# Attention and cross heads one block ahead, first K and q from undivided x, mask tables added as four 64 by 64 tiles at a time

### Which function is being tuned?

```python
h = rmsnorm(x, norm_g)                                    # x (4, 4096, 1024)
(q, k, v, g_attn, u_conv, g_conv, q_cross, g_cross, merge) = split(h @ w_in)
a = sliding_window_attention(q, k, v, pos, sinks)         # 8 heads of 64, 2 kv heads, window 128, ALiBi, blocks of 128
y_attn = (a * silu(g_attn)) @ w_o_attn
c = conformer_conv(u_conv, ...)                           # GLU, depthwise conv of width 31, layernorm, silu
y_conv = (c * silu(g_conv)) @ w_pw + b_pw
m = memory_cross_attention(q_cross, rmsnorm(mem, mem_norm_g), w_mem_kv)   # 4 heads, 256 memory tokens
y_cross = (m * silu(g_cross)) @ w_o_cross
gates = sigmoid(merge)                                    # 3 gates of 1024
x = x + (gates[0] * y_attn + gates[1] * y_conv + gates[2] * y_cross) @ w_out
return rmsnorm(x, final_norm_g)
```

### What was edited?

K and q of groups 0 and 1 are projected from x times its gain, and divided by the norm when they leave PSUM; V, the halo and the gates come after them. Scores, and the cross scores, are issued one block ahead of the block whose sums and products run, with two sets of tiles for the exponentials. The mask tables go through four 64 by 64 quarters of the identity instead of one of 128 by 128, with the second table's halves swapped. Squares have tiles of their own for a whole group. GLU and conv gates of group 0 move behind block 15, memory K and V to blocks 13 to 15, five merge items behind the cross heads. The last four rows take their factor on ScalarE and leave by another queue, the last in two halves. Weights and x are laid out in other pieces.

```diff
@@ tensor engine @@
+            def raw_k_and_stats(bi, kb, sb):
+
+                banks.open(e, ("ss", bi), sb, "rln", 1 if bi == 0 else 3)
+                banks.open(e, ("k", bi), kb, "k", bi + 1)
+                for kc in range(KC):
+                    e.wait_ge(S("xg"), 8 * bi + kc + 1)
+                    if bi == 0 and kc == 0:
+                        e.wait_ge(S("w_k"), 16)
...
                     else:
-                        ins = e.matmul(bank(b, 0, hi - lo), lhsT=ones_bf, rhs=sq[kc % 2][:, lo:hi],
+                        e.wait_ge(S("sqP"), kc + 1)
...
                     for g in range(2):
-                        b = banks.open(e, ("s", B, kcb, g), 2 * kcb + g, "exp", 4 * B + 2 * kcb + g + 1)
-                        e.matmul(bank(b), lhsT=ident, rhs=table[:, g, :], start=True, stop=False)
+                        banks.open(e, ("s", B, kcb, g), 2 * kcb + g, "exp", 4 * B + 2 * kcb + g + 1)
+
+                    for g in range(2):
+                        for r in (0, 64):
+                            o = (r + 64 * g) % 128
+                            e.matmul(bank(2 * kcb + g)[o:o + 64, :], lhsT=ident[r:r + 64, r:r + 64],
+                                     rhs=table[r:r + 64, g, :], start=True, stop=False, tile_position=(r, o))
                 for kcb in range(2):
...
             e.wait_ge(S("ones"), 1)
-            stats(0, [(0, 0, 128), (1, 128, 640)])
-            k_unit(0)
-            v_unit(0)
-            halo_unit()
-            for c in range(4):
-                q_unit(0, c)
+            raw_k_and_stats(0, 6, 0)
+            for c, b in ((0, 7), (1, 1), (2, 2)):
+                raw_q(0, c, b)
+            raw_q(0, 3, 3)
+            halo_stats(0)
+            v_unit(0, 4)
+            halo_unit(5)
+            scores(0)
+            scores(1)
             for c in range(4):
                 ga_unit(0, c)
-
-            for B in range(4 * NTG):
+            attend(0)
+            scores(2)
+            attend(1)
+            scores(3)
+            attend(2)
+            attend(3)
+
+            raw_k_and_stats(1, 0, 1)
+            for c, b in ((0, 2), (1, 3), (2, 6), (3, 7)):
+                raw_q(1, c, b)
+            scores(4)
+            v_unit(1, 6)
+
+            for B in range(4, 16):
                 tg, bl = B // 4, B % 4
...
+                if bl == 0:
+                    if B == 4:
+                        scores(5)
...
+                    else:
                         mem_stats()
-                elif tg < 3 and bl == 1:
+                        ga_unit(3, 0)
+                        scores(13)
                     for c in range(1, 4):
+                        ga_unit(tg, c)
+                    turn[0] = 1
+                    attend(B)
+                elif bl == 1:
+                    scores(B + 1)
+                    if n < NTG:
+                        k_unit(n)
+                        v_unit(n, side())
+                    else:
+                        for hd in range(4):
+                            mem_k(hd)
+                    attend(B)
+                elif bl == 2:
+                    scores(B + 1)
+                    if n < NTG:
+                        q_unit(n, 0)
+                        q_unit(n, 1)
+                    else:
+                        mem_v(0)
+                    attend(B)
+                else:
+                    if n < NTG:
+                        q_unit(n, 2)
+                        q_unit(n, 3)
+                        attend(B)
+                        scores(B + 1)
+                    else:
+                        mem_v(1)
+                        for c in range(4):
+                            glu_halo(c)
+                        attend(B)
+
+            turn[0] = 2
+            for c in range(4):
+                glu(0, c)
+            for c in range(4):
+                gc_unit(0, c)
...
                 ln_stats(tg)
+                if nx == NTG:
+                    cross_scores(0)
...
+            for H in range(16):
                 tg, hd = H // 4, H % 4
-                cross_scores(H)
-                if H > 0:
-                    cross_attend(H - 1)
-                if tg + 1 < NTG:
+                if H == 14:
+                    merge_item(0)
+                if H + 1 < 16:
+                    cross_scores(H + 1)
...
+                cross_attend(H)
+
+            for n in range(1, len(order)):
                 tg, c, i = order[n]
                 merge_item(n)
...
@@ scalar engine @@
-                        if B > 0 and kcb == 0 and g == 0:
-                            e.wait_ge(*banks.full(("o", B - 1)))
+                        if B > 1 and kcb == 0 and g == 0:
+                            e.wait_ge(*banks.full(("o", B - 2)))
                         e.wait_ge(*banks.full(("s", B, kcb, g)))
-                        act(expT[g][kcb], bank(2 * kcb + g), AF.Exp, scale=0.125).then_inc(S("exp"), 1)
+                        act(expT[B % 2][g][kcb], bank(2 * kcb + g), AF.Exp, scale=0.125).then_inc(S("exp"), 1)
...
@@ vector engine @@
+            def raw(bi, p):
+
...
+                for kc in range(k0, k1):
+                    ts(xg[:, kc, :], xs[bi][:, kc, :], col(C_GX + kc), ALU.mult).then_inc(S("xg"), 1)
...
+            def q_scaled(bi, c):
+                e.wait_ge(*banks.full(("q", bi, c)))
+                tt(qT[bi][:, c, :], bank(banks.place["q", bi, c][0]), rstd[bi][:, 0:TG], ALU.mult).then_inc(S("q"), 1)
...
@@ gpsimd @@
                 for kc in range(KC):
-                    n = 8 * (bi - 1) + kc
-                    e.wait_ge(S("xs%d_%d" % (sl, kc)), 16 * (bi // 2 + 1))
-                    if kc >= 2:
-                        e.wait_ge(S("sq_used"), 7 * bi + kc - 1)
-                    elif bi >= 2:
-                        e.wait_ge(*banks.full(("ss", bi - 1, 0)))
-                    tt(sq[kc % 2][:, 0:512], xs[sl][:, kc, 0:512], xs[sl][:, kc, 0:512], ALU.mult).then_inc(S("sqP"), 1)
+                    e.wait_ge(S("x%d_%d" % (bi, piece_of[bi][kc])), 16)
+                    tt(sqx[bi][:, kc, :], xs[bi % 2][:, kc, :], xs[bi % 2][:, kc, :], ALU.mult).then_inc(S("sqP"), 1)
...
-            e.wait_ge(S("xs0_3"), 16)
-            load("w_kv", w_kv, wkv_d)
-            e.wait_ge(S("xs0_7"), 16)
-            load("w_q", w_q, win_d[0])
-            e.wait_ge(S("w_q"), 16)
-            load("w_ga", w_ga, win_d[1])
+            e.wait_ge(S("x0_2"), 16)
+            for c in range(4):
+                load("w_q%d" % c, w_q[:, c], win_d[0][:, c])
+            load("w_v", w_v, wv_d)
+            for c in range(4):
+                load("w_ga%d" % c, w_ga[:, c], win_d[1][:, c])
             e.wait_ge(S("E32"), 3)
...
@@ sync, the last rows @@
+            for t in range(12, 15):
+                e.wait_ge(S("row"), t + 1)
+                e.dma_start(out=out_d[t * 128:(t + 1) * 128, :], in_=zbuf[t]).then_inc(S("out4"), 16)
+            e.wait_ge(S("rowB"), 1)
+            e.dma_start(out=out_d[15 * 128:, TG:], in_=zbuf[15][:, TG:]).then_inc(S("out4"), 16)
+            e.wait_ge(S("rowA"), 1)
+            e.dma_start(out=out_d[15 * 128:, 0:TG], in_=zbuf[15][:, 0:TG]).then_inc(S("out4"), 16)
```

More of the change, by code:

```diff
@@ L175, in view @@
         return A.view(R0 + off, shape, dtype)
-    mw = [view(s * SLAB, [KC, 512], BF) for s in range(5)]
+    mw = [view(s * SLAB, [4, KC, 128], BF) for s in range(5)]
     tm = [view(54784 + 6144, [TG], F32), view(40960, [TG], F32), view(43008, [TG], F32)]
@@ L227, in build_program @@
     vtok = A.alloc([17, 128], BF)
-    expT = [[A.alloc([512], BF) for _ in range(2)] for _ in range(2)]
+    expT = [[[A.alloc([512], BF) for _ in range(2)] for _ in range(2)] for _ in range(2)]
     bias_prev = A.alloc([2, 512], BF)
@@ L234, in build_program @@
     tmul = A.alloc([512], F32)
-    sq = [A.alloc([640], BF) for _ in range(2)]
     rstd = [A.alloc([640], F32), A.alloc([512], F32)]
     memn = A.alloc([KC, 256], BF)
[L238 to L241, removed]
+    assert A.cur <= R0 + XS, (A.cur - R0, XS)
+    A.cur = R0 + XS
+    xs = [A.alloc([KC, TG], F32)]
+    xh = A.alloc([KC, HALO], F32)
+    xs.append(A.alloc([KC, TG], F32))
+    xg = A.view(gA_off + 8192, [KC, TG], BF)
+    sqx = [hT[1], hT[1], hT[2], hT[3]]
+    sqh = A.view(hT_off + 2 * SLAB, [KC, HALO], BF)
+    rm = rstd[0][:, 0:256]
     A.cur = R0 + XS + 20480
@@ L245, in build_program @@
     dtmp = [A.alloc([128], F32) for _ in range(4)]
-    blocks = [(0, 640), (640, 1152), (1152, 1664), (1664, 2176)]
+    pieces = [[(0, 2), (2, 4), (4, 6), (6, 7), (7, 8)]] + [[(0, 2), (2, 4), (4, 6), (6, 8)]] * 3
+    piece_of = [[next(i for i, (a, b) in enumerate(ps) if a <= kc < b) for kc in range(KC)] for ps in pieces]
     inv_sqrt_d = 1.0 / math.sqrt(128.0)
@@ L261, in build_program, with H_AT, merge_banks, z_banks @@
             zview("h", 2, 0), zview("h", 2, 1), zview("c", 0), zview("x", 0)]
+    zg = zview("x", 3)
     def v3(a):
         return a.rearrange("p (a b) -> p a b", a=4)
[L267 to L273, removed]
```

(192 more changed lines are left out.)

498 lines of the change are left out of this document (227 added, 271 removed).

### Where does the old version spend its time?

One profiled execution on the slowest core, in us unless ns is written; L12 is line 12 of the kernel. 1 busy time (PEld: TensorE's weight loads), 2 busy tenths in 40 slices (PEclk: granted clock), 3 DMA queues, 4 the chain that ended last, 5 costly groups with the idle time before them and its releaser, 6 DMA issues.

```text
span 777.4 us, 10917 instructions; the slowest of 8 cores (775.5 to 777.4 us)
## 1 busy us (share of the span) xinstructions
PE 672.3 (86%) x3536; PEld 287.7 (37%) x3536; DVE 319.5 (41%) x495; ACT 305.9 (39%) x478; POOL 113.4 (15%) x150
## 2 busy tenths in 40 slices
PE   2586787899778499998799888999999999999984
PEld 0232232343323144443344333444444444444431
DVE  5814353443323145545433334334444444444434
ACT  4032252535566155655667674222222222222212
POOL 1324304100000000000200002111222222222212
PEclk9897898899899699999999999999999999999998
DMA  8686700180023822231199402901102200221112
GB/s 184 98 269 79 140 1 1 31 132 1 1 59 65 159 58 51 65 94 50 27 161 166 81 0 43 121 22 60 55 28 75 88 35 37 96 106 55 54 56 109
DMA packets 27702, 58.54 MB, mean 75 GB/s; under 512 B 3584, under 2 KB 17152, under 8 KB 25600
## 3 DMA queue, kind: packets, MB, share of 16 engines
q0 software_dynamic: 8912, 29.89, 21.2%
q1 hardware_dynamic: 18736, 27.95, 12.9%
HBM read 62.09 MB, written 8.39 MB: 91 GB/s over the span
## 4 chain that ended last, share of the span: by engine, by line
PE 65%; ACT 12%; DVE 7%; issue 7%; DMA 4%; POOL 2%; SPq 1%; DVEq 0%; ACTq 0%; POOLq 0%
PE psum L300 38%; PE psum L508 10%; ACT arena L636 8%; PE psum L523 7%; ACT L636 4%; DVE arena L842 4%; PE psum L447 3%; DVE arena L850 2%; DMA arena<-arena 2%; POOL arena L1147 2%; SPq L1289 1%; DMA arena<-xT 1%; DMA arena<-wkv 1%; PE psum L366 1%; PE psum L380 1%
## 5 line engine op out<-in xcount | busy, mean ns | idle before, releaser
L300 PE MATMUL psum<-arena 128*128 128x512 bf16 x1696 | 407.0, 388 | 38.0 <-ACT arena L636 24.4
L300 PEld LDWEIGHTS psum<-arena 128*128 128x128 bf16 x1696 | 164.8, 99 | 258.8 <-issue 78.3
L636 ACT ACTIVATE arena<-psum 128x512 bf16<-128x512 f32 (+1 forms) x260 | 145.2, 595 | 194.6 <-PE psum L300 178.7
L842 DVE TENSOR_TENSOR arena<-psum,arena 128x512 f32<-128x512 f32 (+2 forms) x132 | 99.8, 756 | 156.4 <-PE psum L508 58.2
L636 ACT ACTIVATE arena<-arena 128x512 f32<-128x512 f32 (+5 forms) x102 | 74.6, 732 | 146.9 <-DVE arena L842 137.8
L1147 POOL TENSOR_TENSOR arena<-arena 128x512 f32<-128x512 f32 (+4 forms) x84 | 86.5, 1041 | 276.0 <-DVE arena L850 201.7
L842 DVE TENSOR_TENSOR arena<-arena 128x512 f32<-128x512 f32 (+2 forms) x102 | 63.9, 627 | 121.5 <-ACT arena L636 113.1
L508 PE MATMUL psum<-arena 128*128 128x512 bf16 x384 | 99.4, 381 | 0.0
L636 ACT ACT_TABLE_LOAD x42 | 53.9, 1283 | 49.8 <-PE psum L300 31.3
L850 DVE SCALAR_TENSOR_TENSOR arena<-arena 128x512 bf16<-128x512 f32 (+3 forms) x64 | 55.9, 924 | 42.1 <-ACT arena L636 40.8
L636 ACT ACTIVATE arena<-psum,arena 128x512 bf16<-128x512 f32 (+4 forms) x58 | 35.1, 649 | 72.5 <-PE psum L447 30.2
(11 more groups left out here) (58 smaller groups left out, 193.1 us busy)
## 6 DMA issues: line engine op xcount, KB each, us to landing
arena<-win POOLq DMA_DIRECT2D x13, 1024.0 KB, 16.8
arena<-xtok SPq DMA_DIRECT2D x16, 512.0 KB, 6.0
out<-arena POOLq DMA_DIRECT2D x16, 512.0 KB, 3.0
arena<-arena SPq DMA_DIRECT2D x96, 67.5 KB, 2.1
arena<-xT SPq DMA_DIRECT2D x24, 256.0 KB, 10.7
arena<-wo POOLq DMA_DIRECT2D x3, 1024.0 KB, 30.0
arena<-xT SPq DMA_DIRECT2D x8, 320.0 KB, 8.3
arena<-arena SPq DMA_DIRECT2D x32, 67.4 KB, 2.1
```

The lines of the kernel that those rows point to most:

```text
L300: ins = e.matmul(bank(b), lhsT=w[:, kc, c * 128:(c + 1) * 128], rhs=src[:, kc, :], start=kc == 0, stop=kc == KC - 1)
L636: return e.activation(out=out, in_=in_, func=func, **kw)
L842: return e.tensor_tensor(out=out, in0=in0, in1=in1, op=op)
```

### How long did it take before?

| what | before |
|---|---|
| time, median of 3 runs (lowest to highest) | 778.97 us (778.49 to 779.26) |
| the profiled execution: its own time | 779.21 us |
| its span on the slowest core | 777.4 us |
| TensorE (PE) busy | 672.3 us, 86% |
| VectorE (DVE) busy | 319.5 us, 41% |
| ScalarE (ACT) busy | 305.9 us, 39% |
| of it, 42 table loads | 53.9 us |
| GpSimd (POOL) busy | 113.4 us, 15% |
| mean granted TensorE clock of that core | 0.948 of full speed |

### Did it help?

The kernel now needs 5.3% less time.

The changed kernel takes 738.3 us (median), before 779.1 us; the ratio is 0.9474 with a 95% interval of 0.9455 to 0.9492. That is 41 us less, where 71 us less were forecast, and 2 us above the range. The profiled execution took 737.7 us, its span on the slowest core is 736.2 us.

What follows compares the result with a forecast made beforehand. TensorE was taken to bound the kernel from the convolution to the last output row, and its waits ahead of that. 779 - 63 (earlier convolution) - 5 (cross heads) - 3 (tail) = 708 us, range 690 to 736.

Steps and rivals of the forecast that it cites:

- this handshake: Sums of squares: no longer through two buffers, where each matmul waited about 0.6 us for GpSimd.
- the GLU and gates: Behind block 15: first GLU and conv gates, 96 matmuls, take 25 us, to about 190, and cover the 15.8 us relayout.
- The masks: Attention blocks: 1.04 us per block drops to about half if four tiles run together, 7 us over 16 blocks.
- Scores one block ahead: Attention blocks: with scores one block ahead, the exponentials run under projections.
- a group time that held: Attention: four blocks take 32 us, as old blocks 8 to 11; three such groups end near 165 us.
- The opposite fear: Attention: one-ahead scores block TensorE's queue, blocks keep 13.5 us each, about 783 us in all; slower had chance 0.04.
- The head: Kernel start: K and q start on raw x, first scores near 35 us, fourth block's end near 67 us.
- The mark to count from: Convolution: from 265 us, behind a relayout alone for 15.8 us, to near 202 us, 63 earlier.
- late weights, the colder clock and new waits: Ahead of the convolution: an allowance of 12 us added, putting its start near 202 us.
- The cross heads: Behind the convolution: 8 of 40 us idle; 5 us back without sigmoid and exponential tables alternating.
- The tail: Kernel end: its 11 idle us lose 3.

### Why the forecast had the direction right and the size wrong

**What made the kernel faster.** The forecast was 708 us, range 690 to 736; the kernel takes 738.3 us, 41 us less than before. The largest single cause is the sums of squares: before, GpSimd and TensorE passed two tiles back and forth, and TensorE waited 13.8 us in them. With whole-group tiles for the squares as the only edit, the old kernel took 764.3 us, 15 us less (ratio 0.979, interval 0.975 to 0.983); this handshake the forecast had named. Behind it come the cross heads (last convolution to first output row 171.2 us before, 162.9 after; 5.5 us of it by issuing cross scores one ahead, read from six cores), the relayout, for which TensorE waited 10.5 us before and 4.5 after, since the GLU and gates now run while it goes, and the tail behind the last matmul, 10.4 to 7.9 us. The masks give at most 4 us. From the first masks to the end of the GLU and gates the cores took 188.3 us before and 161 after; of these 27 us the squares account for 13.8 and the masks for at most 3.8, so some 9 to 13 us I have not assigned. The rows place most of them in blocks 12 to 15 with the GLU and gates (length, busy PE, PEld, DVE, ACT, POOL, clock, DMA, GB/s; before, then after, where memory K and V are in it too):

```profile
193.86:242.48 48.62, 36.76 (x226) 14.60 (x225) 15.53 (x34) 27.99 (x43) 0.00 (x0) 0.89 0.12 28
```

```profile
168.06:218.30 50.24, 46.91 (x324) 21.93 (x328) 22.66 (x49) 26.36 (x46) 1.30 (x4) 1.00 0.38 67
```

TensorE stood idle 11.9 us there before and 3.3 after, and its granted clock was 0.89 and 1.00. The likeliest cause is that tanh and silu tables no longer alternate there with the exponentials (7 table loads before, 3 after; TensorE's wait for ScalarE 6.6 and 1.2 us), but I didn't try that alone, and the new order of the projections is a rival.

**Scores one block ahead.** The forecast said that with scores one block ahead the exponentials would run under projections. They do so without it: with scores at their own block the changed kernel takes 736.7 us, no more than with them ahead, and TensorE goes from 3.6 us of projections to the sums without a wait. This step named the wrong cause, for a group time that held: I took 98 us for blocks 4 to 15, from an old group without the handshake, and they took 97. The opposite fear, that scores one ahead block TensorE's queue until ScalarE has emptied their banks and keep the blocks at 13.5 us each, did not come true: they took 8.1 us each, and the masks waited 1.2 us for ScalarE in all. In the cross heads, where I had not priced it, one ahead was worth 5.5 us.

**The head, the step that failed most.** I put the first scores near 35 us, because K and q start on raw x. They started at 57.3 us, later than the 54.1 before: 22 of the 30 us that are missing. I costed TensorE and the transfers there and put VectorE's work at nothing: it now builds the mask tables in more instructions, with x times gain between them, and then makes K, q, the normalised x and the halo in one queue. GpSimd's work shows in the length of its rows. VectorE (L944, L952), then GpSimd (L1296), in the head of the changed kernel:

```profile
18.17 0.29 DVE L944 TENSOR_TENSOR arena<-arena 128x128 f32<-128x128 f32 x1
...
18.71 8.35 DVE L944 TENSOR_TENSOR arena<-arena 128x128 f32<-128x128 f32 x1
...
44.47 10.55 DVE L952 SCALAR_TENSOR_TENSOR arena<-arena 128x512 bf16<-128x512 f32 x10
```

```profile
19.78 7.12 POOL L1296 TENSOR_TENSOR arena<-arena 128x4096 bf16<-128x4096 bf16 x1
44.87 17.04 POOL L1296 TENSOR_TENSOR arena<-arena 128x512 bf16<-128x512 f32 x16 [17.96 <-DMA arena<-xm]
```

A product of 0.29 us took 8.35 us and ended 0.2 us behind GpSimd's 7.12 us product (the expansion of the depthwise weights); its first 1.1 us lie before that, while GpSimd was issuing weight loads. The eight halo products, the end of the third row, went at about 1.05 us each, the pace of GpSimd's squares. The Trainium skill's page "SBUF — State Buffer" (Who interferes with whom) says that a VectorE instruction with two SBUF inputs contends with a GpSimd instruction that reads SBUF, for a pair of ports under an exclusive lock; VectorE's rows agree. With the squares held back until the halo was normalised and the expansion put behind the last block, the ten products of the third row and the sixteen squares took:

```profile
35.11 3.51 DVE L952 SCALAR_TENSOR_TENSOR arena<-arena 128x512 bf16<-128x512 f32 x10
```

```profile
38.89 15.99 POOL L1296 TENSOR_TENSOR arena<-arena 128x512 bf16<-128x512 f32 x16 [19.95 <-DVE arena L952]
```

The first scores then started at 43 us, and the last block ended 13 us earlier too (183.4 against 196.8 us); the kernel took 729.1 us, 9 us less. So the mechanism of raw K and q is right, and the term was mis-sized by what VectorE does ahead of it; the remaining 8 us between 43 and 35 weren't taken apart, but in that run too VectorE is busy 27.1 of the 29.2 us from 10.0 to 39.2 us. The trace of the kernel before already held the sign, which the forecast did not use: there the eight halo products, beside the same expansion, took 9.34 us, and TensorE waited for them (VectorE, GpSimd, TensorE):

```profile
27.30 9.34 DVE L850 SCALAR_TENSOR_TENSOR arena<-arena 128x128 bf16<-128x128 f32 x8
```

```profile
27.56 7.08 POOL L1147 TENSOR_TENSOR arena<-arena 128x4096 bf16<-128x4096 bf16 x1
```

```profile
34.95 2.10 PE L338 MATMUL psum<-arena 128*128 128x128 bf16 x8 [8.36 <-DVE arena L850]
```

**The mark to count from.** I let the convolution of the kernel before start at 265 us, behind a relayout that stands alone for 15.8 us. Its first two convolutions (1.9 us each) and two GLU units (7.1 us) had already run from 242.5 us on; TensorE waited only 10.5 us of the 15.8, ahead of the third. I so credited 10.9 us of work that wasn't saved.

**The other terms.** I allowed 12 us for late weights, the colder clock and new waits. What stood in their place was 15.6 us between block 3's end (85.1) and block 4's scores (100.7), 11.9 of it K, q and the sums of squares of group 1, work that I hadn't listed, and 4.5 us of wait for the relayout. Luck made up these 8 us: blocks 0 to 3 took 28 us where I had 32, and the GLU and gates behind block 15 took 21 where I had 25. The cross heads gave 8 us where I had 5, but not for my reason: issuing cross scores one ahead gave 5.5 of it, and at most 2.9 are left for the sigmoid and exponential tables that I had named. The tail gave 2.5 where I had 3. Taken together, 708 us, plus 20.6 for a convolution at 222.8 instead of 202.2 us, plus 10.9, minus 3, plus 0.5, is 737.

**The masks.** Four quarters together, half the time: 0.56 us per block against 0.97 from start to start, as forecast. The Trainium skill's page "TensorEngine Tiling (Array Packing)" (Overview) gives 64 by 64 as four independent tiles; the 0.56 us agree. But of 6.6 us on TensorE's queue little came through: with whole masks the changed kernel took 739.6 us, 1.3 us more, which is within the noise.

### What carries over to other kernels?

When a change lets one engine start early, cost the whole queue of the engine that feeds it, and look at what GpSimd runs beside VectorE at that time. Check which instruction a wait stands ahead of before counting the work behind it. And try each part of a bundle alone: here the new order of scores gave nothing in the attention blocks, where 3.6 us of projections covered the exponentials anyway, and 5.5 us in the cross heads, while a pair of tiles made whole gave 15 us.

### What did the runs show of the hardware?

One 7.1 us GpSimd product, the expansion of the depthwise weights, cost VectorE about as much wherever it was put. In the head it made a product of 0.29 us take 8.35; behind the last block it made a 128x30 tensor-scalar, with one tensor of SBUF as input, take 7.23 us where the next takes 0.24. Cut in eight pieces of 1.01 us with nothing between them, it still held one VectorE product for 5.84 us, until the eighth was done (5.83 to 5.85 us on all eight cores).

GpSimd's squares let VectorE in about once in each, at 1.05 us a VectorE product: ten of them took 10.55 us beside the squares and 3.51 without. GpSimd lost little: its sixteen squares took 17.04 us with them and 15.99 behind them. In the program each square stands behind a wait for x and the eight pieces don't; that this makes the difference was not tried.
